# Split square sums in the mixer, a later place for the attention's value products, another pass order in the MLP

## The diff under test

Six heads (all but 1 and 7) get their sum of squares by two fp32r products in place of one float32 product: ScalarE squares `po` a second time into an fp32r tile `sq_hi`, VectorE subtracts (`square_low`, one slot behind the squares, ahead of the slot's gating and decay products) into `sq_lo`, and TensorE multiplies the ones, now declared fp32r, by both. `sq_lo` lies on `sq[:, 0]` and `sq_hi` on `rinv[:, 0]`. In a slot with both a sum and decay levels ScalarE takes the decays ahead of the weight's high part. In the attention the value products go from the steps with `j % 4 == 2` to those with `j % 4 == 3`, and both halves of `att_out` one step later. In the MLP, P2's first token tile takes its four matmuls that need no low part of the weight first, behind a wait for the high part, and waits for the low part between them and the two that need it.

```diff
--- before.py
+++ after.py
@@ -142,6 +142,11 @@
         MIXES[max(square_slot[o] + gap, gate)].append(o)
         SUMS[square_slot[o] + gap - 1].append(o)
 
+    WHOLE_SUMS = [o for i in range(1, len(SLOTS)) for o in SUMS[i] if o in SQUARES[i - 1]] + [7]
+
+    def squares_said(count):
+        return sum(1 if o in WHOLE_SUMS else 3 for o in range(count))
+
     def rows(w, c0, c1):
         return w[:, c0:c1].rearrange("(k p) c -> p k c", p=P)
 
@@ -316,19 +321,25 @@
         w_hi = sb("w_hi", [P, SPLIT, UNIT], F32R)
         w_lo = sb("w_lo", [P, SPLIT, UNIT], F32R)
         ident = sb("ident", [P, P])
-        ones = sb("ones", [P, P])
+        ones = sb("ones", [P, P], F32R)
         eps = sb("eps", [P, 1])
         gbc = sb("gbc", [P, D])
         vec = sb("vec", [P, V_ROWS])
         lbt = sb("lbt", [P, 6, HEADS])
         w_gate = sb("w_gate", [2 * GATE_RANK, HEADS * GLA_DK])
         ropec = sb("ropec", [P, 2])
-        sq = sb("sq", [P, 2, T])
         tmp = sb("tmp", [P, 2, T])
-        rinv = sb("rinv", [P, 2, T])
         tok = sb("tok", [P, 16, NT])
 
 
+        with ExitStack() as sums:
+            sq = sb("sq", [P, 2, T], F32, sums)
+            rinv = sb("rinv", [P, 2, T], F32, sums)
+        with ExitStack() as sums:
+            sq_lo = sb("sq_lo", [P, T], F32R, sums)
+            sb("beside_sums", [P, T], F32, sums)
+            sq_hi = sb("sq_hi", [P, T], F32R, sums)
+        sb("under", [P, 4, T])
         with ExitStack() as s0:
             a_hl = sb("a_hl", [P, KD, 2, T], F32R, s0)
         a_hi, a_lo = a_hl[:, :, 0, :], a_hl[:, :, 1, :]
@@ -781,7 +792,7 @@
 
...
@@ -1024,6 +1035,8 @@
                     act.wait_ge(o_sum, o)
                     act.wait_ge(mix_ready, o)
                 nc.scalar.activation(sq[:, 0, :], po[:, :], ACT.Square).then_inc(o_sq, 1)
+                if o not in WHOLE_SUMS:
+                    nc.scalar.activation(sq_hi[:, :], po[:, :], ACT.Square).then_inc(o_sq, 1)
                 nc.scalar.activation(sq[:, 1, :], po[:, :], ACT.Copy).then_inc(o_read, 1)
 
             def head_norm(o):
@@ -1041,10 +1054,13 @@
                     evacuate(*tile)
                 for o in SUMS[i]:
                     head_norm(o)
-                if col is not None:
+                late = bool(SUMS[i] and items)
+                if col is not None and not late:
                     pump(unit_no[tile])
                 for p, lv in items:
                     decay(p, lv)
+                if col is not None and late:
+                    pump(unit_no[tile])
                 for o in MIXES[i]:
                     head_high(o)
                 for o in SQUARES[i]:
@@ -1309,6 +1325,8 @@
                     nc.scalar.activation(prob[:, j % 3, 0:width], s_bank[j % 3][:, 0:width], ACT.Exp,
                                          bias=stat[:, 3, j:j + 1], scale=r_q[:, j % 4:j % 4 + 1],
                                          accum_out=stat[:, 1, j:j + 1]).then_inc(prob_exp, 1)
+                if j == 4 * MLA_HEADS:
+                    att_out(MLA_HEADS - 2)
                 if j >= 2:
                     i = j - 2
                     h, qb = divmod(i, 4)
@@ -1328,8 +1346,8 @@
                     elif step == 6:
                         query_high(2 * a + 1)
                         pump(unit_no[("qn", a)])
-                if j >= 7 and j % 4 == 3:
-                    att_out(j // 4 - 1)
+                if 8 <= j < 4 * MLA_HEADS and j % 4 == 0:
+                    att_out(j // 4 - 2)
             att_out(MLA_HEADS - 1)
             for u in range(SPLIT):
                 split_high(act, OO + SPLIT + u)
@@ -1452,8 +1470,12 @@
                 dve.wait_ge(f_gate, p + 1)
...
+            def square_low(o):
+                dve.wait_ge(o_sq, squares_said(o + 1) - 1)
+                nc.vector.tensor_tensor(sq_lo[:, :], sq[:, 0, :], sq_hi[:, :].bitcast(F32), ALU.subtract).then_inc(o_sq, 1)
 
             def head_gate(o):
                 dve.wait_ge(o_rinv, o + 1)
@@ -1514,6 +1536,9 @@
                     evacuate(*tile)
                 if i == IDLE_SLOT:
                     split_low(dve, EO + SPLIT - 1)
+                for o in SQUARES[i - 1] if i >= 1 else ():
+                    if o not in WHOLE_SUMS:
+                        square_low(o)
                 for o in MIXES[i]:
                     head_gate(o)
                 planes_first = len(items) > 4
@@ -1876,7 +1901,7 @@
                     elif step == 7:
                         query_low(2 * a + 1)
                         pump(unit_no[("qn", a)])
-                if j >= 8 and j % 4 == 0:
+                if j >= 9 and j % 4 == 1:
                     att_out(j // 4 - 2)
             att_out(MLA_HEADS - 1)
             for u in range(SPLIT):
@@ -1955,7 +1980,7 @@
             pe.wait_ge(consts_ready, 3)
             pe.wait_ge(grow_in, 16)
...
@@ -2076,9 +2101,13 @@
             misc_read = []
 
             def head_sum(o):
-                pe.wait_ge(o_sq, o + 1)
+                pe.wait_ge(o_sq, squares_said(o + 1))
                 pe.wait_ge(o_read, o + 1)
-                nc.tensor.matmul(po[:, :], ones[:, :], sq[:, 0, :], start=True, stop=True).then_inc(o_sum, 1)
+                if o in WHOLE_SUMS:
+                    nc.tensor.matmul(po[:, :], ones[:, :].bitcast(F32), sq[:, 0, :], start=True, stop=True).then_inc(o_sum, 1)
+                    return
+                nc.tensor.matmul(po[:, :], ones[:, :], sq_lo[:, :], start=True, stop=False)
+                nc.tensor.matmul(po[:, :], ones[:, :], sq_hi[:, :], start=False, stop=True).then_inc(o_sum, 1)
 
             def transpose_keys(p):
                 pe.wait_ge(xl_ready, (p + 1) * (LEVELS + 2))
@@ -2182,12 +2211,22 @@
                     what, unit = OPERANDS[name]
                     s = b - 1
                     u = unit_no[(unit, layer, s)]
-                    if tt == 0:
-                        pe.wait_ge(lo_ready, u + 1 + BODY * i)
-                        pe.wait_ge(block_low[what], SUBS * layer + s + 1 + i)
                     wh, wl = slot(u, T)
                     hi, lo = block_of(what)
                     c = slice(tt * P, (tt + 1) * P)
+                    if tt == 0:
+                        pe.wait_ge(block_low[what], SUBS * layer + s + 1 + i)
+                        if name == "P2":
+                            pe.wait_ge(hi_ready, u + 1 + BODY * i)
+                            for k in range(2):
+                                nc.tensor.matmul(dst, lo[:, k, c], wh[:, k, :], start=start and k == 0, stop=False)
+                                nc.tensor.matmul(dst, hi[:, k, c], wh[:, k, :], start=False, stop=False)
+                        pe.wait_ge(lo_ready, u + 1 + BODY * i)
+                        if name == "P2":
+                            for k in range(2):
+                                ins = nc.tensor.matmul(dst, hi[:, k, c], wl[:, k, :], start=False, stop=stop and k == 1)
+                            ins.then_inc(prod_done, 1)
+                            return
                     for k in range(2):
                         ins = mm3(dst, hi[:, k, c], lo[:, k, c], wh[:, k, :], wl[:, k, :], start and k == 0, stop and k == 1)
                     ins.then_inc(prod_done, 1)
@@ -2421,7 +2460,7 @@
                     out_head("oo", 2, t, o, OO_ORDER)
                 if 2 <= j:
                     transposes(j - 2)
-                if j >= 6 and j % 4 == 2:
+                if j >= 7 and j % 4 == 3:
                     values(j // 4 - 1)
 
             def oo_first():
```

More of the change, by code:

```diff
@@ L783, in _ @@
         def _(pool):
-            nc.gpsimd.memset(ones[:, :], 1.0).then_inc(consts_ready, 1)
+            nc.gpsimd.memset(ones[:, :].bitcast(F32), 1.0).then_inc(consts_ready, 1)
             nc.gpsimd.memset(eps[:, :], EPS).then_inc(consts_ready, 1)
@@ L1454, in cumulate @@
                     s = slice(c * P, (c + 1) * P)
-                    ins = nc.vector.tensor_tensor_scan(b_sb[:, s], ones[:, :], t_f[:, s], 0.0, ALU.mult, ALU.add)
+                    ins = nc.vector.tensor_tensor_scan(b_sb[:, s], ones[:, :].bitcast(F32), t_f[:, s], 0.0, ALU.mult, ALU.add)
                 ins.then_inc(b_ready, 1)
+            def square_low(o):
+                dve.wait_ge(o_sq, squares_said(o + 1) - 1)
+                nc.vector.tensor_tensor(sq_lo[:, :], sq[:, 0, :], sq_hi[:, :].bitcast(F32), ALU.subtract).then_inc(o_sq, 1)
             def head_gate(o):
@@ L1957, in _ @@
             for h, g_bank in ((0, po), (1, misc)):
-                nc.tensor.matmul(g_bank[:, :], ones[0:1, :], grow[:, h * T:(h + 1) * T], start=True,
+                nc.tensor.matmul(g_bank[:, :], ones[0:1, :].bitcast(F32), grow[:, h * T:(h + 1) * T], start=True,
                                  stop=True).then_inc(gain_ready, 1)
```

## The program it belongs to

```python
# layer 0: eight heads of chunked gated linear attention (HGRN2 and GLA), then per head
o_a = rmsnorm(o_a, hg_norm).reshape(B, T, HG_VD) * jax.nn.silu(hg)      # and o_b alike
m = jnp.concatenate([o_a, o_b], axis=-1) @ w_out
# layer 1: latent attention, 8 heads, blocks of 128 queries
p = jax.nn.softmax(s, axis=-1).astype(v.dtype)
o = jnp.einsum('bhqk,bkhv->bqhv', p, v)
# both layers
def sq_relu_mlp(h, w1, w2):
    return jnp.square(jax.nn.relu(h @ w1)) @ w2
```

## Where the time went without the edit

| | before |
|---|---|
| median of three timed runs | 1178.19 us (1178.11 to 1179.73) |
| the profiled execution: time | 1178.88 us |
| its span, first to last instruction | 1177.1 us |
| TensorE busy | 1161.2 us (99%) |
| VectorE busy | 798.0 us (68%) |
| ScalarE busy | 624.8 us (53%) |
| GpSimd busy | 128.8 us (11%) |

### One profiled run, no edit

How to read it: one execution, slowest core, us unless ns; L and a number is a source line. 1 busy time by engine, 2 the same in 40 slices (tenths; PEclk the granted TensorE clock), 3 DMA queues, 4 the chain that set the end, 5 groups by cost and what they waited for, 6 DMA issues and landing times.

```text
span 1177.1 us, 16287 instructions
## 1 busy us (share of the span) xinstructions
PE 1161.2 (99%) x5853; PEld 963.2 (82%) x5853; DVE 798.0 (68%) x1190; ACT 624.8 (53%) x1161; POOL 128.8 (11%) x129
## 2 busy tenths in 40 slices
PE   8999999999999999999999999999999999999997
PEld 7787788888978888888888887878978888888886
DVE  6567767776487678768567368755587677768474
ACT  6554565545564545555446766655565545545432
POOL 2431323400121112110000001000000000000000
PEclk9999999999999999999999999999999999999999
DMA  5321121134232332322322232204332332321321
GB/s 166 98 82 55 55 65 53 63 126 161 100 107 90 107 125 92 103 90 72 108 90 81 74 85 72 66 19 141 111 107 90 107 125 89 98 98 54 93 87 71
DMA packets 87522, 108.20 MB, mean 92 GB/s; under 512 B 9202, under 2 KB 48227, under 8 KB 87460
## 3 DMA queue, kind: packets, MB, share of 16 engines
q1 hardware_dynamic: 85716, 101.87, 27.5%
q0 software_dynamic: 1744, 5.51, 1.5%
HBM read 104.22 MB, written 2.10 MB: 90 GB/s over the span
## 4 chain that ended last, share of the span: by engine, by line
PE 92%; DVE 4%; ACT 3%; issue 1%; DMA 0%; DVEq 0%; ACTq 0%
PE bank L1891 23%; PE bank L1893 23%; PE bank L1892 23%; PE pp L1891 3%; PE pp L1892 3%; PE pp L1893 3%; PE pp L2058 3%; PE po L2402 2%; PE pp L1952 1%; ACT w_hi L624 1%; PE pp L2048 1%; PE po L2069 1%; PE pp L2383 1%; DVE w_lo L633 1%; PE po L2072 1%
## 5 line engine op out<-in xcount | busy, mean ns | idle before, releaser
L1891 PE MATMUL bank<-h_lo,w_hi 128*128 128x512 f32 (+3 forms) x748 | 287.4, 384 | 0.0
L1893 PE MATMUL bank<-h_hi,w_hi 128*128 128x512 f32 (+3 forms) x748 | 284.3, 380 | 0.0
L1892 PE MATMUL bank<-h_hi,w_lo 128*128 128x512 f32 (+3 forms) x748 | 284.1, 380 | 0.0
L1891 PEld LDWEIGHTS bank<-h_lo,w_hi 128*128 128x128 f32 x748 | 140.6, 188 | 28.3 <-issue 1.9
L1893 PEld LDWEIGHTS bank<-h_hi,w_hi 128*128 128x128 f32 x748 | 140.6, 188 | 26.6
L1892 PEld LDWEIGHTS bank<-h_hi,w_lo 128*128 128x128 f32 x748 | 140.7, 188 | 25.0
L622 ACT CAST wx<-raw 128x1024 fp32r<-128x1024 f32 x72 | 74.6, 1050 | 97.4 <-DVE raw L1583 66.2
L1891 PE MATMUL bank<-wx,a_hl 128*128 128x512 f32 x320 | 125.3, 392 | 0.0
L1893 PE MATMUL bank<-wx,a_hl 128*128 128x512 f32 x320 | 124.6, 389 | 0.0
L1892 PE MATMUL bank<-wx,a_hl 128*128 128x512 f32 x320 | 124.5, 389 | 0.0
L1594 DVE TENSOR_TENSOR y<-y,bank 128x512 f32<-128x512 f32 x80 | 54.8, 685 | 87.5 <-PE bank L1893 87.3
(11 more groups left out here) (381 smaller groups left out, 2167.9 us busy)
## 6 DMA issues: line engine op xcount, KB each, us to landing
stage<-in_mlp_w SPq DMA_DIRECT2D x66, 512.0 KB, 3.8
raw<-in_mlp_w SPq DMA_DIRECT2D x50, 512.0 KB, 3.5
stage<-in_ev_w_in SPq DMA_DIRECT2D x28, 512.0 KB, 3.9
spare<-in_mlp_w SPq DMA_DIRECT2D x12, 512.0 KB, 4.8
stage<-in_ev_w_out SPq DMA_DIRECT2D x8, 512.0 KB, 3.8
stage<-in_od_w_out SPq DMA_DIRECT2D x8, 512.0 KB, 3.6
stage<-in_od_w_in SPq DMA_DIRECT2D x10, 256.0 KB, 3.0
x_tok<-in_x SPq DMA_DIRECT2D x4, 512.0 KB, 5.4
```

The costliest lines, as they stand in the source:

```text
L1891: nc.tensor.matmul(dst, wh, xl_, start=first, stop=False)
L1892: nc.tensor.matmul(dst, wl, xh, start=False, stop=False)
L1893: return nc.tensor.matmul(dst, wh, xh, start=False, stop=last)
```

## Forecast, written ahead of the run

TensorE, busy 1161.2 of 1177.1 us, was taken as the bound. Mixer 1.8, MLP 1.8 and attention 3.1 sum to 6.7 us: profiled execution 1172.2, median 1171.5, range 1169.6 to 1175.4.

## On the chip

| | before | after |
|---|---|---|
| median of six runs each | 1178.13 us (1177.87 to 1179.73) | 1171.59 us (1170.69 to 1171.95) |
| the profiled execution | 1178.88 us, span 1177.1 | 1171.47 us, span 1169.7 |

The account below looks back on a forecast made before the run.

Parts of the forecast that it names:

- Sums, heads 3, 5 and 6: Mixer: two fp32r products in place of each float32 sum save 0.40 us per head, 1.2 together.
- Heads 0 and 1: Mixer: the subtraction at head 0 delays decay products, head 1 waits for the same engines; 0.3 of 0.40 us gained.
- Head 2: Mixer: the sum stands right behind its squares and waits; saving 0.40 less 0.2, so 0.2 us.
- Head 4: Mixer: decays come 0.49 us later, a wait of about 0.3 appears at head 5's outputs; head 4 keeps 0.1.
- The mixer: The six split sums together save 1.8 us; at most 2.4 if nothing waits.
- P2: MLP, both layers: four matmuls fill 0.91 us of each first wait, 0.37 stays; 1.8 us saved in all.
- Attention: Moving value products and att_out one step later removes six waits of 3.6 us, adds 0.5; 3.1 us saved.
- the term for the old waits: Attention: six waits, counted start to start as 0.54, 0.66, 0.51, 0.66, 0.73 and 0.48 us, 3.6 in all, go.
- Rivals: Half the attention's gain returns, chance 0.22; most waits move on, 0.08; sums wait for VectorE, 0.03; only sums gain, 0.05.

Follow-up runs that it names:

- head 2 whole: Changed kernel with head 2's sum again one float32 product, without second square or subtraction: 1172.13 us, ratio 0.9949.
- attention alone: Kernel before with only the attention's change, value products and both halves of att_out one step later: 1174.93 us, ratio 0.9968.
- P2 alone: Kernel before with only the MLP's change, P2's first token tile taking its four matmuls without a weight's low part first: 1176.43 us, ratio 0.9983.
- head 4 whole: Changed kernel with head 4's sum again one float32 product, without second square or subtraction: 1172.05 us, ratio 0.9947.
- the doubled one: Changed kernel with a second VectorE operation of the same size ahead of each of the six subtractions: 1173.62 us, ratio 0.9957.
- the 24 waits: Changed kernel with 24 already fulfilled waits on ScalarE, placed ahead of the high part of head 2's output: 1171.78 us, ratio 0.9943.
- the three edits: Changed kernel with both P2 tiles' high-part matmuls first, head 2's sum behind key transposes, and a projection weight's low part behind the attention's first maximum: 1169.82 us.

## Looking back

### Why the prediction was right, step by step

- **Sums, heads 3, 5 and 6**: 0.42, 0.40, 0.42 found for 0.40 each.
- **Heads 0 and 1**: by the table 0.45 and 0.39 up to 122 us in the two profiles, less 0.07 and 0.10 at head 1's pairs: 0.38 and 0.29 for 0.3.
- **Head 2**: the sign was wrong, -0.2 for +0.2. The wait is 0.50 and not 0.2. 0.28 of it is ScalarE's square, which starts 0.39 to 0.40 behind VectorE in all eleven profiles with the split in their code, head 2 whole among them, and 0.11 to 0.12 in the three without it (the one before, attention alone, P2 alone); its cause is open, and the prediction had no term for it. The first product behind a wait also costs 0.11 more than one that follows another, which I had not counted.
- **Head 4**: 0.0 for 0.1, by the mechanism named: a wait of 0.33 at head 5's outputs and 0.08 behind it. Its source, ScalarE's second square, is shown by the run with head 4 whole; that VectorE's subtraction has no part in it, by the doubled one.
- **The mixer**: 1.5 and 1.4 us for 1.8, 1.3 alone. The term that failed is head 2's, forecast at +0.2 and measured at -0.18 and -0.21.
- **P2**: 0.88 + 0.94 for 1.8. The remaining wait, 0.34 and 0.39 for 0.37, was in front of the fifth product.
- **Attention**: 3.7 for 3.1. All six waits went, and the three new ones are 0.14 each, as forecast at `j` = 7, 15 and 23. The excess of 0.6 is in the term for the old waits, which took start-to-start distances only up to the stalled product. The product behind four of the six waits, the three of the values and the output projection's, lost 0.10 more, 0.4 in all; and two short gaps ahead of the transposes at `j` = 10 and 18, 0.09 each, went as well. I had credited the pair of values and `att_out`; the values alone do it.
- **Rivals**: nothing comes back (attention alone leads by 3.93 us at the end and 3.89 at 806 us); VectorE's six subtractions took 0.67 to 0.69 us each in the changed kernel, none of them the 1.53 of the earlier trace rows; and each of the three parts gives by itself.

The predicted 1171.5 came as close as it did, 0.1 us, partly by luck, because errors cancelled: the mixer was 0.3 too high and the attention 0.6 too low. Of the 7.4 us between the two profiles 0.4 are the start.

### What to carry to other kernels

Count room and stalls from start to start, and add the slower first product behind a wait to what a removed wait gives back. Splitting a product into cheaper ones paid here only where their operands were long ready: at the head whose sum stood right behind its squares it lost time, and at one more the extra work on ScalarE took all of it back 17 us later. Where a wait for a low part stands, put the passes of every tile that need only the high part ahead of it.

### What the runs showed of the hardware

**One overlap of GpSimd and VectorE has two outcomes.** The step at 140 us in the table goes with the time of three decay products that VectorE takes while GpSimd subtracts. VectorE and GpSimd in the changed kernel, then in the run with head 4 whole, whose instructions up to here are the same:

```profile
115.70 2.79 DVE L1424 TENSOR_TENSOR xl<-y,dec 128x512 f32<-128x512 f32 x3
116.46 4.91 POOL L828 TENSOR_TENSOR dec<-b_sb 128x512 f32<-128x512 f32 x3 [17.72 <-DVE xl L1424]
```

```profile
115.90 1.86 DVE L1424 TENSOR_TENSOR xl<-y,dec 128x512 f32<-128x512 f32 x3
116.65 5.05 POOL L828 TENSOR_TENSOR dec<-b_sb 128x512 f32<-128x512 f32 x3 [17.74 <-DVE xl L1424]
```

GpSimd starts 0.76 and 0.75 us behind them, yet they take 2.79 us in one and 1.86 in the other. Only the third of them differs, 1.60 against 0.67 us. GpSimd's first subtraction does the opposite, 1.48 against 2.07: in one outcome VectorE is held up, in the other GpSimd. Of the fourteen profiles eight show 2.77 to 2.79 and six 1.86 to 1.91, nothing between; before and after fell on the long side both. Five of the six short ones gain 0.6 us on TensorE by 140 us (P2 alone, head 2 whole, head 4 whole, the 24 waits, the three edits); the sixth, with the split sums and ScalarE's old order, gains nothing there. By this one profile the new order is worth more than its 0.4 when the products are short; no second profile shows it. The outcome moves the profiles by 0.6 us, and a comparison of single profiles has to leave it out. How TensorE comes to gain was not tested. The Trainium skill, GPSIMD Engine Reference, Specifications, says that GpSimd shares its SBUF interfaces with VectorE and contends with VectorE's instructions that have two SBUF inputs, as these decay products have. Both outcomes agree with that.

**A weight can arrive late.** In the run with the 24 waits the last weight of the output projection reached ScalarE at 800.54 in place of 798.31 in the changed kernel, though it was asked for alike, at 793.92 and 794.02 (it landed at 800.51 and 798.29), and TensorE lost 1.6 us:

```profile
800.54 1.05 ACT L633 CAST wx<-stage 128x1024 fp32r<-128x1024 f32 x1 [3.23 <-DMA stage<-in_od_w_out]
...
801.62 1.23 DVE L642 TENSOR_TENSOR wx<-stage,wx 128x1024 fp32r<-128x1024 f32 x1 [3.05 <-ACT wx L633]
...
803.50 0.50 PE L1918 MATMUL bank<-wx,a_hl 128*128 128x512 f32 x1 [1.35 <-DVE y L1562]
```

TensorE's wait is put down to VectorE's last operation (L1562), but VectorE itself was late because it had waited for this weight. The run with head 2 whole lost 0.5 at the same place, the others less than 0.1. Why the transfer came late is not known, and whether the shorter attention has to do with it was not tried.
